# A transformer layer on eight cores: the cast of the output weights in 64 pieces, the modulation weights in eighths

## The edit

The cast of `w_out` leaves the place after the last modulation block and becomes 64 casts of 16 rows (32 KB written each), one beside each pair of the casts of `w_up` and `w_down`. The modulation weights are loaded in eight parts instead of four, and go to the front of the list `later` instead of its end; the first block's load moves from ahead of the steps into that list. The products of a block are placed on every third step, from 52 steps before its side work.

```diff
@@ cast_weights(r), GpSimd
         G.dma_start(out=k.wdn_scr[r * 44:(r + 1) * 44, :], in_=k.w_down[r * 44:(r + 1) * 44, :]).then_inc(k.st_wc, 16)
+        G.dma_start(out=k.wout_scr[r * 16:(r + 1) * 16, :], in_=k.w_out[r * 16:(r + 1) * 16, :]).then_inc(k.st_wc, 16)
@@ p2_gpsimd, after the last modulation block
             G.dma_start(out=b.wap[:], in_=k.w_attn_proj.rearrange("(k p) n -> p k n", p=128)).then_inc(k.ld_wm, 16)
             G.dma_start(out=b.wcp[:], in_=k.w_conv_proj.rearrange("(k p) n -> p k n", p=128)).then_inc(k.ld_wm, 16)
-            G.dma_start(out=k.wout_scr[:, :], in_=k.w_out[:, :]).then_inc(k.st_wc, 16)
...
-    G.wait_ge(k.st_wc, 16 * 129)
+    G.wait_ge(k.st_wc, 16 * 192)
@@ load_mod(x, part), SyncE
-        Y.dma_start(out=b.wr[:, 2 * part:2 * part + 2, :],
-                    in_=k.w_ada.rearrange("(k p) n -> p k n", p=128)[:, 2 * part:2 * part + 2, c0:c0 + 512]).then_inc(k.ld_wr, 16)
-        if x in (0, 1, 6, 7) and part == 3:
+        Y.dma_start(out=b.wr[:, part:part + 1, :],
+                    in_=k.w_ada.rearrange("(k p) n -> p k n", p=128)[:, part:part + 1, c0:c0 + 512]).then_inc(k.ld_wr, 16)
+        if x in (0, 1, 6, 7) and part == 7:
@@ p2_sync
-    for part in range(4):
-        load_mod(0, part)
     load_prompt(1)
-    later = [("h", 1, part) for part in range(4)] + [("head", 1, part) for part in range(4)]
+    later = [("mod", 0, part) for part in range(8)] + [("h", 1, part) for part in range(4)] + [("head", 1, part) for part in range(4)]
...
             elif w[0] in ("row", "col") and nm < 8:
-                later += [("mod", nm, part) for part in range(4)]
+                later[:0] = [("mod", nm, part) for part in range(8)]
@@ mod_op(x, i), VectorE
-            V.wait_ge(k.ld_wr, 64 * (x + 1))
+            V.wait_ge(k.ld_wr, 128 * (x + 1))
@@ p2_vector
-        n0 = side[mods[x]][3][0] - 70
+        n0 = side[mods[x]][3][0] - 52
         for i in range(16):
-            mod_at[n0 + 4 * i] = (x, i)
+            mod_at[n0 + 3 * i] = (x, i)
```

## What the kernel has to compute

```python
def trunk_layer(x, mod, lp, lam, lam_init, ctx_k, ctx_v, rope):
    shift1, scale1, gate1, shift2, scale2, gate2 = jnp.split(mod, N_MOD, axis=-1)
    h = rmsnorm(x, lp['w_norm1']) * (1.0 + scale1) + shift1
    mix, k, v = token_mixer(h, lp, lam, lam_init, ctx_k, ctx_v, rope)
    x = x + gate1 * mix
    h = rmsnorm(x, lp['w_norm2']) * (1.0 + scale2) + shift2
    up = dwconv(h @ lp['w_up'], lp['w_ffn_dw'])
    ff = (jax.nn.silu(up[..., :D_FF]) * up[..., D_FF:]) @ lp['w_down']
    x = x + gate2 * ff
    return x, k, v
...
    # in token_mixer
    s1 = jnp.einsum('bqhd,bkhd->bhqk', qblk[..., :QK_DIM], k1).astype(jnp.float32) * scale
    s2 = jnp.einsum('bqhd,bkhd->bhqk', qblk[..., QK_DIM:], k2).astype(jnp.float32) * scale
    a = jax.nn.softmax(s1, axis=-1) - lam * jax.nn.softmax(s2, axis=-1)
...
    merged = jax.nn.sigmoid(g[..., :D_MODEL]) * attn_out + jax.nn.sigmoid(g[..., D_MODEL:]) * conv_out
    return merged @ lp['w_out'], k, v
...
mod_lat = (jax.nn.silu(c) @ w_ada[l] + b_ada[l])[:, None, :]
```

## Where the time went without the edit

| | before |
|---|---|
| time, median of 3 runs | 3568.16 us |
| profiled execution, its own time | 3553.27 us |
| its span (slowest core, core 3) | 3551.7 us |
| spans of the 8 cores | 3525.2 to 3551.7 us |
| TensorE matmul busy | 3321.1 us (94%) |
| ScalarE busy | 2145.5 us (60%) |
| VectorE busy | 1807.6 us (51%) |
| GpSimd busy | 1111.5 us (31%) |
| mean granted TensorE clock, core 3 | 0.974 |
| HBM read, written | 287.20 MB, 134.08 MB |

### Its profile

One profiled execution on the slowest core, in us unless ns is written; L12 is line 12 of the kernel. 1 busy time (PEld: TensorE's weight loads), 2 busy tenths in 40 slices (PEclk: granted clock), 3 DMA queues, 4 the chain that ended last, 5 costly groups with the idle time before them and its releaser, 6 DMA issues.

```text
span 3551.7 us, 106129 instructions; the slowest of 8 cores (3525.2 to 3551.7 us)
## 1 busy us (share of the span) xinstructions
PE 3321.1 (94%) x41048; PEld 1992.6 (56%) x41048; DVE 1807.6 (51%) x3150; ACT 2145.5 (60%) x3124; POOL 1111.5 (31%) x1253
## 2 busy tenths in 40 slices
PE   7999958999899999899999789989999999999998
PEld 6455536667666666666776534434444444555443
DVE  0555314455444554334334355555676567666655
ACT  1666637777767777677777654545555455455553
POOL 1000011133131331313313256753333333333333
PEclk9999989999999999999999899999999999999999
DMA  9655675333433343523211189971112211111111
GB/s 193 149 139 152 158 161 123 84 98 85 116 94 84 89 122 94 113 68 82 75 47 50 44 282 304 301 257 66 42 42 66 66 47 36 64 49 51 56 54 42
DMA packets 265558, 376.76 MB, mean 106 GB/s; under 512 B 49087, under 2 KB 195355, under 8 KB 263980
## 3 DMA queue, kind: packets, MB, share of 16 engines
q1 hardware_dynamic: 242556, 320.65, 30.7%
q0 software_dynamic: 22512, 49.34, 7.7%
HBM read 287.20 MB, written 134.08 MB: 119 GB/s over the span
## 4 chain that ended last, share of the span: by engine, by line
PE 61%; ACT 12%; issue 9%; POOL 8%; DVE 4%; DMA 4%; SPq 1%; POOLq 0%; ACTq 0%; DVEq 0%
PE pO L1112 10%; PE pD L1833 10%; PE pS L1093 9%; PE pX L1130 9%; POOL actT L1791 6%; ACT PT L1213 6%; PE pM L55 3%; PE pa L55 3%; PE pb L55 3%; ACT ta L1905 2%; ACT ta L1917 2%; PE pX L1141 2%; PE pq L55 2%; PE pk L55 2%; PE pv L55 2%
## 5 line engine op out<-in xcount | busy, mean ns | idle before, releaser
L1213 ACT ACTIVATE PT<-pS 128x1024 bf16<-128x1024 f32 x1152 | 1107.5, 1024 | 418.3 <-PE pS L1093 417.6
L1112 PE MATMUL pO<-Vh,PT 64*128 64x129 bf16 x16384 | 667.8, 221 | 32.5 <-issue 24.1
L1112 PEld LDWEIGHTS pO<-Vh,PT 64*128 64x128 bf16 x16384 | 532.9, 96 | 43.6 <-issue 37.3
L1093 PE MATMUL pS<-qTt,kTh 64*128 64x128 bf16 x8192 | 417.0, 221 | 61.6 <-ACT PT L1213 37.9
L1791 POOL TENSOR_TENSOR actT<-ta,tb 128x510 bf16<-128x510 f32 (+3 forms) x242 | 286.7, 1185 | 460.3 <-ACT ta L1905 384.9
L1833 PE MATMUL pD<-wdn,actT 128*128 128x512 bf16 (+3 forms) x1804 | 399.0, 379 | 4.1 <-POOL actT L1791 3.7
L1093 PEld LDWEIGHTS pS<-qTt,kTh 64*128 64x128 bf16 x8192 | 264.9, 95 | 234.4 <-issue 230.5
L1917 ACT ACTIVATE ta<-pa,colsC 128x510 f32<-128x510 f32 (+3 forms) x242 | 157.2, 649 | 380.8 <-POOL actT L1791 306.2
L1979 DVE SCALAR_TENSOR_TENSOR ta<-pa,colsC,ta 128x510 f32<-128x510 f32 (+3 forms) x484 | 339.0, 700 | 93.7 <-ACT ta L1917 54.7
L1979 DVE SCALAR_TENSOR_TENSOR tb<-pb,colsC,tb 128x510 f32<-128x510 f32 (+3 forms) x484 | 337.6, 697 | 28.3 <-ACT tb L1917 1.4
L1130 PE MATMUL pX<-hTw,wg 128*128 128x512 bf16 x1280 | 341.1, 390 | 1.3 <-DVE gt L1285 1.0
(11 more groups left out here) (193 smaller groups left out, 4694.7 us busy)
## 6 DMA issues: line engine op xcount, KB each, us to landing
xt<-xs SPq DMA_DIRECT2D x40, 512.0 KB, 7.1
g_scr<-gt SPq DMA_DIRECT2D x160, 128.0 KB, 1.8
gr<-g_scr SPq DMA_DIRECT2D x80, 256.0 KB, 8.4
x3t<-xs SPq DMA_DIRECT2D x40, 512.0 KB, 6.9
x_scr<-x1t SPq DMA_DIRECT2D x40, 512.0 KB, 5.4
xh<-x_scr SPq DMA_DIRECT2D x34, 512.0 KB
xc<-gluT_scr SPq DMA_DIRECT2D x128, 135.0 KB, 3.2
wr<-w_ada SPq DMA_DIRECT2D x32, 512.0 KB, 5.7
```

Of the source, the lines that this page charges most:

```text
L1093: last = T.matmul(b.pS[n % 2][:, a, t * 128:(t + 1) * 128], lhsT=keys(u, nt * ss + t)[a * 64:(a + 1) * 64, :], rhs=b.qTt[u % 4][a * 64:(a ...
L1112: last = T.matmul(b.pO[:, r, a * VW:a * VW + 129], lhsT=b.PT[n % 4][64 * r:64 * r + 64, a * 512 + t * 128:a * 512 + (t + 1) * 128], rhs=va ...
L1213: S.activation(out=b.PT[n % 4][:], in_=b.pS[n % 2][:].rearrange("p a q -> p (a q)"), func=AF.Exp, scale=0.125).then_inc(k.exp_done, 1)
```

## A guess before measuring

TensorE was taken to set the time through the attention stage, busy 47.89 of 50 us where undisturbed. The terms 4.5 + 5.6 + 2 - 1 = 11 us off 3568 gave 3557 us, between 3541 and 3570.

## Timing with the edit

The edit hardly moved the run time (-0.49%).

| | before | after |
|---|---|---|
| time, median | 3567.99 us (8 runs) | 3553.29 us (8 runs) |
| ratio after to before | | 0.9951, 95% interval 0.9931 to 0.9971 |
| profiled execution, its own time | 3553.27 us | 3556.98 us |
| span of the slowest core | 3551.7 us (core 3) | 3555.4 us (core 0) |
| GpSimd's drain at the end of the attention stage | 4.58 us | 10.22 us |

A forecast was written before the change was run, and what follows sets the result against it.

The forecast's parts named there:

- The burst of three casts: Attention stage, three weight casts together: TensorE loses about 8.8 us; moving the output weights' cast out returns about half, 4.5 us.
- 64 issues on GpSimd: Attention stage: the moved cast's bytes return as 64 issues of 32 KB, run on GpSimd, which is mostly idle.
- small collisions: Attention stage: products on every third step and the 64 extra casts cost perhaps 1 us.
- Both waits for the modulation weights: Attention stage: VectorE's two waits, 17.5 us, cost TensorE 4.2 and 1.4 us; both should go, returning 5.6 us.
- The start of the stage: Attention stage's start: 2048 KB of modulation weights leave in part, returning an estimated fifth of 11 us lost, 2 us.
- The rival: Attention's 64 units: small casts and eighths delay query and gate transfers 0.3 us each, costing 19 us, about 3576; no separate chance.

## Review

### Why the prediction was right in its sum and wrong in its parts

The forecast was 3557 us, 11 us less than 3568. Measured were 3553 us and a ratio of 0.9951 (0.9931 to 0.9971), 17.5 us less; in another job the change measured 0.9962. The direction and the size came out, but by luck: two of the three gains were not where the forecast put them, the third was sized too small, and one cost was missing. In what follows an exponential is one of the 1184 steps of the attention stage, a stretch between two of them is a mean over the 8 cores of a trace, and a core mean is the mean span of the cores over every execution in which all four cores of their die had a granted clock of 0.97 or more, with one standard error.

**The main cause.** The change is faster because the modulation weights are loaded in eighths of 256 KB instead of quarters of 512 KB, one on every second step in both, so also at half the pace. On one chip the core mean was 3553.2 ± 0.9 us before, 3543.7 ± 1.6 with the whole change, and 3552.4 ± 1.0 with the whole change but quarters: 8.7 us of the 9.5 hang on it. (By the slowest core, the metric, the change was worth about 14 us in that job and 17.5 in the first; what makes it more than 9.5 isn't known.) On another chip the modulation part alone, with the cast left as it was, took 3536.5 us against 3549.4. Size and pace changed together, and no run tells which of them counts. What the traces show of the way: where a block of these weights was loaded near the next head's keys and values, other transfers of the same steps landed after 5.2 and 4.9 us with quarters and 3.1 and 2.7 us with eighths, TensorE's stop in front of the same matmul was 2.38 against 1.29 us on the two cores shown (over the 8 cores the longest stop there averages 2.3 and 1.2 us), and the stretch took 30.1 us in the mean of five traces with quarters and 27.3 in that of six with eighths. The profile names no releaser for this stop and its like. That TensorE waits in it for its own instructions is inferred, from three things: it falls on the same matmul in 74 of 88 cores of all traces; the page counts 338 packets, 5.54 MB, in an instruction queue, 16 KB each; and of the 1385 such stops of over 1 us in the attention stage of all traces, 1347 end 1.1 to 1.7 us after one of these packets landed, which chance would give for 10%. The stops add up to 35.7 us per core with the change in quarters and to 32.9 and 29.2 us in two traces of the change, so 3 to 6.5 of the 8.7 us; what the rest is stays open (part of it may be the clock, granted at 0.94 over the 30 us around the longer stop and at 1.00 around the other). The Trainium skill, "Runtime: NRT & Kernel Launch", section "Instruction fetch mechanics", says that an engine's instructions are refilled in 16 KiB blocks over DMA and that the cost is mostly hidden; the packet size agrees, and the stops of 1 to 5 us in busy stretches would be the part that isn't hidden. No run here took the refills away to test it.

**"The burst of three casts costs 8.8 us and half of it, 4.5 us, comes back."** Right in kind, too small. Without the output weights' cast the 50 exponentials around the burst took 65.7 to 68.0 us in every trace, with it 74.0 to 77.8: 6.0 us at the least, and 7.4 between the traces of before and after (74.0 and 66.6). Half by bytes was a poor measure for the share of the loss. The 63.6% that the forecast called the software queue's share of the transfer time is its share of the whole stretch on the 16 DMA engines; of their busy time (0.83 of the stretch) it was 77%.

**"Its bytes come back as 64 issues on GpSimd, which is mostly idle", with 1 us for small collisions.** This step failed. The cast moved alone gave nothing, a core mean of 3550.0 ± 1.7 us against 3549.4 ± 1.0. GpSimd's drain ahead of the barrier at the stage's end went from 4.58 to 10.22 us on all 8 cores, and the next stage starts right behind it; with the cast in 16 pieces it was 6.29 us, so here it grew by about 0.1 us for each further transfer that GpSimd issued in the stage. The rest went to the small casts inside the attention: with the cast as one piece in the projection stage, the exponentials were done in 1505 us instead of 1513 and 1517 in the two traces of the change. An idle engine was taken for a free one; its busy share says nothing of what it owes at the next barrier.

**"Both waits for the modulation weights go: 5.6 us."** They went, 17.5 us of VectorE's waiting, in every run whose products were moved later, but they didn't make the kernel faster by 5.6 us. The longer wait lay between exponentials 400 and 405 on all 8 cores, and TensorE then waited for VectorE for 1.9 to 4.7 us. With the products moved later and nothing else, the stretch 400 to 420 took 28.2 us instead of 31.7: 3.5 us, near the 4.2 of the forecast. The shorter wait gave nothing back: the stretch 140 to 160 behind it took 31.8 us instead of 30.7. And the kernel as a whole kept little: 3552.1 ± 2.7 against 3553.3 ± 1.5 us, a gain of 1.2 with an error of 3.1. The step that failed is the one from "VectorE waits here" to "all that TensorE loses here is this wait, and it comes back". The row of TensorE itself had been there to read: at 1028 us, in the middle of that wait, it stopped 2.63 us with "issue" as the reason, not VectorE.

```profile
1028.27 0.27 PE L1112 MATMUL pO<-Vh,PT 64*128 64x129 bf16 x3 [2.63 <-issue]
...
1033.64 0.37 PE L1148 MATMUL pX<-identb,onb 128*128 128x128 bf16 x2 [2.34 <-DVE onb L1261]
```

Only the second of these two stops of the kernel before (2.34 us) was VectorE's; the first is of the kind that stayed, 4.3 us on one core of the changed kernel. Some of the gain also went back elsewhere: the eighths take 16 steps to issue instead of 8, and the stretch from exponential 230 to 250 became longer, 26.8 and 25.8 us in two traces of the change against 23.8. On core 2 of the first, five eighths go out there from 793 to 802 us beside three rounds of small casts, where the last quarter had gone out at 786 us, and TensorE stops 3.1 us with "issue".

**"The start of the stage gains 2 us because the first block's weights leave it."** They didn't leave it. Before, the four quarters went out from 508.6 us (core 3), with the change the eight eighths from 513.1 us (core 1), both in the stretch from 500 to 560 us, which moved 219 GB/s before and 215 after. From exponential 2 to 60 the traces show 88.1 us before, 89.1 and 88.6 us with the change; a stop moved from exponentials 40 to 44 to 36 to 40 and stayed. This step failed at its premise.

**The rival, that many small transfers cost 19 us.** It didn't happen at that size, but half of its object was right: the small casts, with the drain that they lengthen, cost about as much as the burst had, so that the cast's part came to zero. The eighths, its other half, were the gain.

The sum came out by luck: a gain that wasn't in it (the pieces, 8.7 us) stood in for the waits (5.6) and the start (2), and the larger return of the burst (7.4 instead of 4.5) was cancelled by the drain (5.6) and the small casts.

### What to carry to other kernels

Where loads run beside a TensorE that is 95% busy, try the large background loads in smaller pieces and at a slower pace (here 256 KB on every second step instead of 512 KB was worth 8.7 us), and judge by TensorE's own stops, "issue" among them, not by the engine that waits longest in the same stretch. Where such a stop has no releaser, look whether an instruction packet landed just before its end. Count the transfers that GpSimd issues between two barriers: splitting one cast into 64 cost 5.6 us at the drain, into 16 only 1.7 us, with the same relief of the burst. Best was to take the cast out of the busy stage: the whole change with the cast in the projection stage measured 0.9926 (0.9896 to 0.9956). Only GpSimd's queue could carry it: the Trainium skill, "DMA: Bandwidth & Descriptors", section "SWDGE vs HWDGE vs iDMA", says that a transfer that changes the type has to be issued from GpSimd; in this kernel every cast is in that queue, and no run tried another.

### What the runs showed that was not expected

GpSimd's drain is the same to 0.01 us on all cores of a kernel and goes with the number of its transfers since the last barrier: 4.50 us for 179, 4.58 for 180, 6.29 for 195, 10.22 for 243. That is 0.08 to 0.11 us for each further one. It is no price from the first transfer on: 180 of them would be 16 us or so. A drain of the same engine after the merge stage, in which it issues none, took 2.38 us; the one after the projection stage took 1.08 us behind 5 transfers and 1.16 behind 6. Why it depends on transfers that had landed hundreds of us before (on core 0 the last of the 64 was issued at 1747 us, the drain began at 2029 us) stays open.

The profile of one execution can be off by as much as the effect. The kernel before measured a core mean of 3549.4, 3553.3 and 3553.2 us in three jobs, and 3539.6 us in its profiled execution (the mean of its 8 spans); the changed kernel 3545.1 us in its profiled execution, which was the slower of the two.
